# Hybrid two-layer decoder trunk on eight cores: FFN passes reordered around the GLA cores, norms and one attention output moved

## The chip, the cores and the metric

The program runs on all eight cores of one Trainium2 chip. Each core computes one of the eight sequences of the batch, and the cores exchange nothing. Engines of a core: PE (TensorE, matmuls and transposes), DVE (VectorE), ACT (ScalarE), POOL (GpSimd) and SP (SyncE, which here only starts DMAs). Each engine takes its instructions in program order. The metric is the device time of the slowest core, in microseconds (us).

## What is computed

`x` has 8 sequences of 4096 tokens of width 1024. Two layers, each of this form (from the reference):

```python
for i in range(DEPTH):                      # 2 layers
    g, w_in, w_down = ffn_pre[i]
    x = x + 0.5 * swiglu_ffn(rms_norm(x, g), w_in, w_down)     # hidden width 2816
    x = x + mixers[i](rms_norm(x, mix_norms[i]))               # 0: GLA, 1: differential attention
    g, w_in, w_down = ffn_post[i]
    x = x + 0.5 * swiglu_ffn(rms_norm(x, g), w_in, w_down)
return rms_norm(x, final_norm)

def swiglu_ffn(h, w_in, w_down):
    gate, up = jnp.split(h @ w_in, 2, axis=-1)
    return (jax.nn.silu(gate) * up) @ w_down
```

Gated linear attention (GLA) carries a state of 128 x 256 for each of 4 heads from chunk to chunk, so its groups of tokens run in order. Differential attention is causal: a group needs keys and values of all groups before it.

## The kernel before

**Groups.** The 4096 tokens are eight groups of 512 (`NG`), each of four blocks of 128 (`NS`). A group's `x` stands in one of two SBUF buffers `xt[0]`, `xt[1]`, and its normed, transposed copy in one of two buffers `hT`. Between stages `x` goes to DRAM (`xs`) and comes back.

**Stages of one group.** `ffn(0)` (layer 0, first FFN), `glaproj` (projections of GLA), `glacore` (chunks, state), `glaout` (output projection, adds to `xt`), `ffn(1)`; then `ffn(2)`, `dproj` (q, k, v of attention, kept in DRAM), `attention`, `attout`, `ffn(3)`. An FFN has a gate/up part (22 panels of 512 KB, each 16 matmuls of 512 columns) and a down part (8 sums over 22 matmuls; its 11 panels go into `wdn`). In traces `sb_ring` holds the panels of all other products, four at a time, and `sb_work` what is between stages.

**Order of work.** Stages are Python generators. `run(dense, side, every)` steps through a dense stage, and after each `every` us of nominal time takes one step of `side` (`prologue`: load `x`, then norm; `loads`: load `x` alone). With a credit per us of dense time it also takes steps of `mixq`, where a `glacore` or an `attention` waits: so these are spread over the matmuls of an FFN. `mix_drain` runs what is left of one, with nothing dense beside it. `sched(delay, ...)` puts a function into a list that `tick` runs when nominal time has come. Nominal times set the order alone.

**Norm.** `norm` issues a square on ACT (`norm_a`) and `rsqrt`, seven small operations on POOL; 4.4 us later DVE scales the block into one of two buffers `hb` (`norm_h`); 1.8 us later PE transposes it and DVE writes `hT` (`norm_t`). Its PSUM bank is one of three (5 to 7) that `next_d` hands out in turn, to matmuls as well.

**Weights.** They come as f32 (`wpan`), 164 panels. The first use of a panel fetches it through POOL's queue, cast to bf16 (`sb_ring<-wpan`, `sb_wdn<-wpan`); even panels are then stored as bf16 (`wbf`), odd ones only after a second such fetch (`save`). Panels not yet used are converted in the background: `bg_step` fetches one into the staging buffer `gf` and, at its next call, has SP store it. Every later use loads bf16 over SP's queue. `plan` is the list of panels in order of use; `ring_fill` keeps four ahead. On SP's queue stand, in program order, panel loads, loads and stores of `x`, and stores of converted panels; one that waits holds up those behind it.

**Before:** `ffn(0)` of group 0 and its projection come first. Then for each group g: `glacore(g)` beside `ffn(0)` of group g+1 (beside `ffn(2)` of group 0 at the end), `glaout(g)`, `glaproj(g+1)`, and `ffn(1)` of group g alone, with the load and norm of group g+2 as its side work. The norm behind an FFN's or output's end follows directly, block by block, as it becomes ready. The first use of `ffn(1)`'s panels comes before the background has converted them; `again` has its odd panels put at the head of the background list.

## Time and profile before

| | |
|---|---|
| runs | 6345.11, 6438.08, 6901.95 us (median 6438.08) |
| profiled execution | 6343.43 us; span of its slowest core 6342.4 us |
| spans of the cores | 6312.8 to 6342.4 us |
| PE busy | 92% of the span |
| DVE, ACT, POOL busy | 34%, 35%, 18% |
| mean granted clock of PE | 0.979 of 2.4 GHz |
| DMA | 1111.77 MB, mean 175 GB/s |

An engine is busy while an instruction of it runs; what a row gives as idle stands with the one that ended it. The granted clock has two levels, 1.2 and 2.4 GHz; a value between them in a stretch is a mean over both. The DMA share is the mean busy share of the core's 16 DMA engines.

### The profile page before, as it was taken

The page shows a single profiled execution, that of the slowest core. Times are in us where ns is not written, and L with a number is a line of the kernel's source. Part 1 is how long each engine was busy: PE and PEld are TensorE (multiplying, and loading weights), DVE is VectorE, ACT ScalarE, POOL GpSimd, SP SyncE. Part 2 cuts the span into 40 slices and gives each one's busy share as a digit, 9 for nine tenths or more (in the row PEclk, how much of TensorE's full clock was granted, in tenths as well). Part 3 has the DMA queues.
Part 4 walks back from the last instruction along what each step waited for, and adds up shares of the span by engine and source line. Part 5 has one row for each costly group of instructions (what it writes and reads, how often), then busy time and mean ns, then how long its engine had stood idle before and what let it go on. Part 6 is the DMA issues. An engine that isn't in the chain of part 4 may idle for free.

```text
span 6342.4 us, 105100 instructions; the slowest of 8 cores (6312.8 to 6342.4 us)
## 1 busy us (share of the span) xinstructions
PE 5811.9 (92%) x36763; PEld 3036.6 (48%) x37344; DVE 2174.4 (34%) x3458; ACT 2197.7 (35%) x3602; POOL 1163.0 (18%) x3276
## 2 busy tenths in 40 slices
PE   6877999999999999999999899998999999999998
PEld 2443454545454545454454545454554444444444
DVE  2432444444444444434333222222223222222223
ACT  1221121212222212222334445454554455445441
POOL 1121111111111111122131312121111211111111
PEclk9998999999999999999999999999999999999999
DMA  9689878787878454464546455453545434443343
GB/s 182 168 210 211 248 211 245 208 249 203 255 207 253 156 176 160 170 188 155 175 140 210 128 164 161 139 188 111 181 126 179 148 130 140 157 159 129 120 143 130
DMA packets 392001, 1111.77 MB, mean 175 GB/s; under 512 B 41775, under 2 KB 148672, under 8 KB 391488
## 3 DMA queue, kind: packets, MB, share of 16 engines
q1 hardware_dynamic: 361776, 1000.69, 47.5%
q0 software_dynamic: 28704, 103.87, 10.2%
q8 instruction: 312, 5.11, 0.3%
q14 instruction: 201, 1.65, 0.1%
q10 hardware_dynamic: 1008, 0.46, 0.0%
HBM read 1015.64 MB, written 193.07 MB: 191 GB/s over the span
## 4 chain that ended last, share of the span: by engine, by line
PE 71%; DMA 12%; ACT 5%; issue 5%; POOL 3%; DVE 3%; SPq 0%; POOLq 0%; ACTq 0%; DVEq 0%
PE ps_all L306 70%; DMA sb_gf<-wpan 4%; ACT sb_work L310 4%; DMA wbf<-sb_gf 2%; DMA sb_ring<-wpan 2%; POOL sb_rq L323 1%; DMA wbf<-sb_ring 1%; PE ps_all L492 1%; DMA sb_ring<-wbf 1%; ACT sb_junk L310 1%; DVE sb_xt L327 1%; DVE sb_hT L316 1%; DMA sb_wdn<-wpan 1%; POOL sb_work L316 1%; DVE sb_work L331 1%
## 5 line engine op out<-in xcount | busy, mean ns | idle before, releaser
L306 PE MATMUL ps_all<-sb_hT,sb_ring 128*128 128x512 bf16 x12395 | 2905.9, 385 | 162.7 <-DMA sb_ring<-wpan 83.1
L306 PEld LDWEIGHTS ps_all<-sb_hT,sb_ring 128*128 128x128 bf16 x12800 | 1232.0, 99 | 1530.6 <-issue 253.8
L310 ACT ACTIVATE sb_work<-ps_all 128x1024 bf16<-128x1024 f32 (+1 forms) x1248 | 1152.2, 923 | 908.7 <-PE ps_all L306 905.0
L306 PE MATMUL ps_all<-sb_wdn,sb_work 128*128 128x512 bf16 x5456 | 1262.1, 381 | 29.9 <-DMA sb_wdn<-wpan 11.3
L306 PE MATMUL ps_all<-sb_work 128*128 128x129 bf16 (+5 forms) x11136 | 1099.0, 254 | 179.9 <-ACT sb_work L310 154.9
L310 ACT ACTIVATE sb_sg<-ps_all 128x512 f32<-128x512 f32 x768 | 457.8, 597 | 2188.2 <-PE ps_all L306 2160.2
L327 DVE SCALAR_TENSOR_TENSOR sb_sg<-sb_sg,ps_all 128x512 f32<-128x512 f32 x768 | 528.1, 688 | 1645.0 <-ACT sb_sg L310 1643.1
L306 PEld LDWEIGHTS ps_all<-sb_work 128*128 128x128 bf16 (+1 forms) x11136 | 634.4, 97 | 853.7 <-issue 823.1
L306 PEld LDWEIGHTS ps_all<-sb_wdn,sb_work 128*128 128x128 bf16 x5632 | 539.7, 98 | 610.9 <-issue 33.4
L316 DVE TENSOR_TENSOR sb_work<-ps_all,sb_sg 128x512 bf16<-128x512 f32 x704 | 486.2, 691 | 515.2 <-PE ps_all L306 510.8
L310 ACT ACTIVATE sb_junk<-sb_xt 128x1024 bf16<-128x1024 f32 x224 | 236.3, 1055 | 602.8 <-DVE sb_xt L327 482.4
L327 DVE SCALAR_TENSOR_TENSOR sb_xt<-ps_all,sb_xt 128x512 f32<-128x512 f32 x256 | 176.7, 690 | 749.4 <-PE ps_all L306 743.3
L306 PE MATMUL ps_all<-sb_ring,sb_hT 128*128 128x256 bf16 x3072 | 362.7, 276 | 10.3 <-DMA sb_ring<-wpan 5.6
L323 POOL TENSOR_SCALAR sb_rq<-sb_ssq 128x1 f32<-128x1 f32 x224 | 43.2, 193 | 1736.9 <-ACT sb_junk L310 1731.1
L323 POOL TENSOR_SCALAR sb_rq<-sb_rq 128x1 int32<-128x1 int32 (+2 forms) x992 | 294.2, 297 | 171.3 <-POOL sb_rq L323 131.0
L306 PEld LDWEIGHTS ps_all<-sb_ring,sb_hT 128*128 128x128 bf16 x3072 | 298.8, 99 | 53.1 <-issue 16.9
L320 DVE TENSOR_SCALAR sb_hb<-sb_xt,sb_rstd 128x1024 bf16<-128x1024 f32 x192 | 146.5, 764 | 341.6 <-POOL sb_rstd L323 341.6
L316 DVE TENSOR_TENSOR sb_hT<-ps_all,sb_norms 128x1024 bf16<-128x1024 bf16 x192 | 234.0, 1219 | 67.3 <-PE ps_all L492 66.7
L306 PE MATMUL ps_all<-sb_ring,sb_work 128*128 128x256 bf16 x2048 | 239.3, 276 | 3.0 <-DVE sb_xt L316 2.0
L492 PE MATMUL ps_all<-sb_ident,sb_hb 128*128 128x128 bf16 x1536 | 124.4, 227 | 123.3 <-DVE sb_hb L320 91.4
L320 POOL TENSOR_SCALAR sb_small<-sb_small,sb_lams 128x4 f32<-128x4 f32 x64 | 20.8, 325 | 1180.5 <-DVE sb_small L957 1139.5
L173 POOL DMA_DIRECT2D sb_gf<-wpan x108 | 63.1, 585 | 900.0 <-DMA wbf<-sb_gf 768.4
(70 smaller groups left out, 2432.2 us busy)
## 6 DMA issues: line engine op xcount, KB each, us to landing
sb_ring<-wbf SPq DMA_DIRECT2D x893, 512.0 KB, 4.4
sb_wdn<-wbf SPq DMA_DIRECT2D x329, 512.0 KB, 5.6
xs<-sb_xt SPq DMA_DIRECT2D x124, 512.0 KB, 3.1
sb_xt<-xs SPq DMA_DIRECT2D x124, 512.0 KB, 5.9
sb_gf<-wpan POOLq DMA_DIRECT2D x108, 512.0 KB, 8.9
wbf<-sb_gf SPq DMA_DIRECT2D x108, 512.0 KB, 4.9
sb_work<-vcache SPq DMA_DIRECT2D x288, 130.0 KB, 4.3
sb_work<-kcache SPq DMA_DIRECT2D x288, 128.0 KB, 3.8
```

Source lines behind the costliest of these rows:

```text
L173: q.h.dma_start(out=o, in_=i).then_inc(sem, 16)
L306: k.op(PE, lambda: nc.tensor.matmul(out, lhsT=lhsT, rhs=rhs, start=start, stop=stop, skip_group_check=skip), reads=reads, writes=writes, i ...
L310: k.op(ACT, lambda: nc.scalar.activation(out=out, in_=in_, func=func, **kw), reads=reads, writes=writes)
L316: k.op(eng, lambda: eng.h.tensor_tensor(out=out, in0=in0, in1=in1, op=op), reads=reads, writes=writes)
L320: k.op(eng, lambda: eng.h.tensor_scalar(out=out, in0=in0, scalar1=s1, scalar2=None, op0=op0), reads=reads, writes=writes)
L323: k.op(eng, lambda: eng.h.tensor_scalar(out=out, in0=in0, scalar1=s1, scalar2=s2, op0=op0, op1=op1), reads=reads, writes=writes)
L327: k.op(eng, lambda: eng.h.scalar_tensor_tensor(out=out, in0=in0, scalar=scalar, in1=in1, op0=op0, op1=op1), reads=reads, writes=writes)
L331: k.op(DVE, lambda: nc.vector.tensor_copy(out=out, in_=in_), reads=reads, writes=writes)
L492: k.op(PE, lambda: nc.tensor.transpose(pt[:, kc, :], hb[q][:, kc * 128:(kc + 1) * 128], ident[:]), reads=[t_hb[q], t_ident], writes=[t_ban ...
```

## The change

1. `ffn(0)` now runs over groups 1 to 6 and then 0 (`F0_ORDER`), one behind the other, with nothing in `mixq`; the load of `x` and the norm of the next group are its side work. Only group 0, the last of them, is normed for GLA at its end. Background conversion starts after the second pass and covers the GLA panels too.
2. Then, for each group g, `glacore(g)` runs directly behind its projection, beside `ffn(0)` of group 7 (g = 0) or `ffn(1)` of group g-1. Its side work every 6.5 us: load `x` of the next group from `xs`, norm it for GLA, and then load `x` of group g for `glaout`. `ffn(2)` of group 0 and `ffn(1)` of group 7 follow alone, then `dproj(0)`, whose side work is the norm of group 1.
3. `glaout` norms with `lag=9.0`: scaling 9 us behind the square, transposes 4 us behind the scaling.
4. `attout(4)` stands behind `ffn(2)` of group 7 instead of group 6 (`ATT_OUT`).
5. `rsqrt` takes an engine; DVE does it in the first prologue and in the norm behind `attout(7)`.

The diff, cut (in `rsqrt` all operations take `eng=eng`; the lambda constants only move):

```diff
-    def rsqrt(dst, src, c0, n, inv_n, reads, t_dst):
+    def rsqrt(dst, src, c0, n, inv_n, reads, t_dst, eng=POOL):
...
-    again = set(range(P_FFN, 2 * P_FFN))
+    again = set()
...
-    def norm(b, s, h, n_idx):
-        norm_a(b, s)
+    def norm(b, s, h, n_idx, lag=4.4, eng=POOL):
+        norm_a(b, s, eng)
 
         def f():
             q = norm_h(b, s)
-            hb_open[q] = sched(1.8, ("h", h), lambda: norm_t(q, h, s, n_idx))
-        sched(4.4, ("h", h), f)
+            hb_open[q] = sched(1.8 if lag < 5 else 4.0, ("h", h), lambda: norm_t(q, h, s, n_idx))
+        sched(lag, ("h", h), f)
...
     def glaout(g, b, hn, n_idx):
...
-                           lambda s: G["t_vv"][s], b, g, hn, n_idx)
+                           lambda s: G["t_vv"][s], b, g, hn, n_idx, lag=9.0)
...
     def attout(g, b, hn=None, n_idx=None, store=True):
...
-                           lambda s: t_ao, b, g, hn, n_idx, store=store)
+                           lambda s: t_ao, b, g, hn, n_idx, store=store, eng=DVE)
...
-    pro = prologue(0, 0, "x", 0, 0)
+    pro = prologue(0, 1, "x", 0, 0, DVE)
...
+    ATT_OUT = {2: 0, 3: 1, 4: 2, 5: 3, 7: 4}
+    F0_ORDER = [1, 2, 3, 4, 5, 6, 0, 7]
...
-    P, Q = 0, 1
-    bx = 0
-    run(ffn(0, 0, bx, P, Q, 1, store="xs"))
...
-    pro = prologue(1 - bx, 1, "x", P, 0)
-    run(glaproj(0, Q), side=pro, every=4.0)
-    bg += GO + FALL[1] + FALL[2] + DIFF_ORDER + DO + FALL[3]
-    bx = 1
+    b = 0
+    for n in range(7):
+        run(ffn(0, F0_ORDER[n], b, b, b if n == 6 else None, 1, store="xs"),
+            side=prologue(1 - b, F0_ORDER[n + 1], "x", 1 - b, 0))
...
+        if n == 1:
+            bg += GLA_ORDER + GO + FALL[1] + FALL[2] + DIFF_ORDER + DO + FALL[3]
+        b = 1 - b
+    v, Q, P = b, 1 - b, b
+    run(glaproj(0, Q))
...
+    for g in range(NG):
+        mixq.append((glacore(g), ("gla", g), None))
+        mstate["rate"], mstate["credit"] = 0.24, 1.0
+        nxt = (g + 1, 1) if g + 1 < NG else (0, 3)
+        side = chain(prologue(1 - v, nxt[0], "xs", Q, nxt[1]), loads(1 - v, g))
+        if g == 0:
+            run(ffn(0, F0_ORDER[7], v, P, store="xs"), side=side, every=6.5)
+        else:
+            run(ffn(1, g - 1, v, P, store="xs"), side=side, every=6.5)
+        mix_drain(("gla", g))
+        v = 1 - v
+        run(glaout(g, v, P, 2))
+        if g + 1 < NG:
+            run(glaproj(g + 1, Q))
...
-    for g in range(NG):
-        more = g + 1 < NG
-        mixq.append((glacore(g), ("gla", g), None))
-        mstate["rate"], mstate["credit"] = 0.24, 1.0
-        ld = loads(1 - bx, g)
-        if more:
-            run(ffn(0, g + 1, bx, P, Q, 1, store="xs"), side=ld, every=24.0)
-        else:
-            run(ffn(2, 0, bx, P, Q, 4, store="xs"), side=ld, every=24.0)
...
-        run(ffn(1, g, bo, P, store="xs"), side=side)
-        P, Q = Q, P
+    run(ffn(2, 0, 1 - v, Q, Q, 4, store="xs"), side=loads(1 - v, 0))
+    run(ffn(1, 7, v, P, store="xs"))
...
+    run(dproj(0, Q), side=prologue(1 - v, 1, "xs", P, 3), every=4.0)
...
-        out = g - 2 if 2 <= g <= 6 else None
+        out = ATT_OUT.get(g)
```

The counts of DMAs move with it: f32 fetches for use 90 before and 49 now, through the staging buffer 108 and 131, loads of `x` from `xs` 124 and 156.

POOL's queue, where `ffn(1)` runs for the first time (group 0). `sb_gf` is the staging buffer, `sb_ring` and `sb_wdn` are the panels that the pass uses. Before:

```order
L173 DMA sb_ring<-wpan 128x2048 x4
L173 DMA sb_gf<-wpan 128x2048
L173 DMA sb_ring<-wpan 128x2048 x2
L173 DMA sb_wdn<-wpan 128x2048
L173 DMA sb_ring<-wpan 128x2048 x2
L173 DMA sb_wdn<-wpan 128x2048
L173 DMA sb_gf<-wpan 128x2048
L173 DMA sb_ring<-wpan 128x2048 x2
L173 DMA sb_wdn<-wpan 128x2048
L173 DMA sb_ring<-wpan 128x2048 x2
```

Now, in the same pass, between the small operations of a norm (`sb_rq`, `sb_rstd`) and the copies of the GLA state (`sb_Sbf`):

```order
L323 TENSOR_SCALAR sb_rstd<-sb_rq 128x1
L173 DMA sb_gf<-wpan 128x2048
L768 CAST sb_Sbf<-sb_Sst 128x256 x2
L323 TENSOR_SCALAR sb_rq<-sb_ssq 128x1
L323 TENSOR_SCALAR sb_rq<-sb_rq 128x1
L320 TENSOR_SCALAR sb_rq<-sb_rq 128x1
L323 TENSOR_SCALAR sb_rq<-sb_rq 128x1 x3
L323 TENSOR_SCALAR sb_rstd<-sb_rq 128x1
L768 CAST sb_Sbf<-sb_Sst 128x256 x2
```

The pass fetches no f32 panel for its own use any more; the norm's operations and the core's stand on one queue with the conversion.

SP's queue in the gate/up part of the pass beside `glacore(1)`. Before (`ffn(0)` of group 2):

```order
L173 DMA sb_wdn<-wbf 128x2048
L173 DMA wbf<-sb_gf 128x2048
L173 DMA sb_ring<-wbf 128x2048 x2
L173 DMA sb_wdn<-wbf 128x2048
L173 DMA sb_ring<-wbf 128x2048
L173 DMA sb_xt<-xs 128x1024
L173 DMA sb_ring<-wbf 128x2048
L173 DMA sb_wdn<-wbf 128x2048
L173 DMA wbf<-sb_gf 128x2048
```

Now (`ffn(1)` of group 0):

```order
L173 DMA wbf<-sb_gf 128x2048
L173 DMA sb_ring<-wbf 128x2048 x2
L173 DMA sb_xt<-xs 128x1024
L173 DMA sb_wdn<-wbf 128x2048
L173 DMA sb_ring<-wbf 128x2048 x2
L173 DMA sb_xt<-xs 128x1024
L173 DMA sb_wdn<-wbf 128x2048
L173 DMA wbf<-sb_gf 128x2048
L173 DMA sb_ring<-wbf 128x2048 x2
L173 DMA sb_xt<-xs 128x1024
L173 DMA sb_wdn<-wbf 128x2048
```

Loads of `x` stand closer together, and there are eight in the pass instead of four, six of them in its gate/up part.

PE at the start of a GLA projection (`sb_glr`: the gate's matmuls; `sb_hb`: transposes of the norm behind `glaout`). Before:

```order
L306 MATMUL ps_all<-sb_ring,sb_hT 128x256 x16
L306 MATMUL ps_all<-sb_wg2b,sb_glr 128x512
L492 MATMUL ps_all<-sb_ident,sb_hb 128x128 x8
L306 MATMUL ps_all<-sb_ring,sb_hT 128x256 x16
L306 MATMUL ps_all<-sb_wg2b,sb_glr 128x512
L492 MATMUL ps_all<-sb_ident,sb_hb 128x128 x8
```

Now:

```order
L306 MATMUL ps_all<-sb_ring,sb_hT 128x256 x16
L306 MATMUL ps_all<-sb_wg2b,sb_glr 128x512
L492 MATMUL ps_all<-sb_ident,sb_hb 128x128 x8
L306 MATMUL ps_all<-sb_ring,sb_hT 128x256 x16
L492 MATMUL ps_all<-sb_ident,sb_hb 128x128 x8
L306 MATMUL ps_all<-sb_ring,sb_hT 128x256 x32
L492 MATMUL ps_all<-sb_ident,sb_hb 128x128 x8
L306 MATMUL ps_all<-sb_ring,sb_hT 128x256 x16
L492 MATMUL ps_all<-sb_ident,sb_hb 128x128 x8
```

The gate matmul in the second of these rows is the first of four before and the last of four now: the transposes have moved behind all four.

## Rows read from the trace of the kernel before

The windows are cut where PE goes from one stage to the next. A row by windows has its bounds, its length, the busy time and count of instructions of PE, PEld (weight loads), DVE, ACT and POOL, the granted clock, the DMA share and GB/s. A row of a timeline has start, length, engine, line, operation, and in brackets the idle time before it with what ended it. A row of a group has busy time and mean ns of one, then idle time. A row of waits has who waits for what: us in total, times, the longest.

**Rows 1.** Page: the chain that ended last, by engine.

```profile
PE 71%; DMA 12%; ACT 5%; issue 5%; POOL 3%; DVE 3%; SPq 0%; POOLq 0%; ACTq 0%; DVEq 0%
```

**Rows 2.** By windows: FFN alone; FFN beside GLA core; both without conversion.

```profile
2170.50:2286.20 115.70, 115.12 (x550) 53.42 (x560) 42.70 (x60) 17.28 (x30) 7.38 (x28) 1.00 0.52 187
2286.20:2411.50 125.30, 123.63 (x653) 61.33 (x665) 61.86 (x110) 29.59 (x68) 21.14 (x81) 1.00 0.49 173
```

**Rows 3.** By windows: first pass, first projection, second pass, first ffn(1).

```profile
15.40:194.50 179.10, 134.46 (x565) 58.35 (x577) 49.70 (x72) 19.20 (x35) 28.65 (x75) 0.91 0.85 174
194.50:257.10 62.60, 53.47 (x394) 36.61 (x396) 29.23 (x45) 25.17 (x42) 14.28 (x38) 0.93 0.73 169
257.10:436.40 179.30, 137.88 (x658) 64.20 (x672) 62.74 (x110) 29.59 (x68) 33.04 (x103) 0.89 0.82 209
509.80:692.90 183.10, 133.53 (x551) 56.76 (x561) 42.80 (x60) 17.28 (x30) 24.45 (x60) 0.89 0.92 210
```

**Rows 4.** By windows, with conversion: two passes beside GLA core, two alone.

```profile
692.90:818.80 125.90, 123.76 (x653) 61.24 (x665) 62.08 (x110) 29.60 (x68) 25.48 (x89) 1.00 0.83 243
1974.70:2100.10 125.40, 123.72 (x652) 61.11 (x664) 61.85 (x110) 29.60 (x68) 23.86 (x86) 1.00 0.72 219
888.90:1014.80 125.90, 117.67 (x550) 53.52 (x560) 42.80 (x60) 17.28 (x30) 12.32 (x37) 0.99 0.88 247
1852.50:1974.70 122.20, 116.21 (x550) 52.80 (x560) 42.70 (x60) 17.28 (x30) 11.67 (x36) 1.00 0.87 253
```

**Rows 5.** By windows: gate/up parts of passes in rows 2 to 4.

```profile
257.10:385.30 128.20, 94.62 (x435) 43.19 (x445) 46.52 (x84) 22.21 (x52) 21.61 (x64) 0.87 0.83 202
1974.70:2057.30 82.60, 82.13 (x428) 40.57 (x436) 45.55 (x84) 22.22 (x52) 14.24 (x50) 1.00 0.94 278
888.90:975.40 86.50, 79.23 (x371) 35.94 (x376) 35.24 (x50) 17.28 (x30) 8.27 (x26) 0.98 0.99 282
2170.50:2247.80 77.30, 76.93 (x371) 35.78 (x377) 35.25 (x50) 17.28 (x30) 7.38 (x28) 1.00 0.71 252
2286.20:2368.80 82.60, 82.13 (x429) 40.64 (x436) 45.59 (x84) 22.22 (x52) 11.52 (x45) 1.00 0.66 227
```

**Rows 6.** By windows: attention projections 0 and 1.

```profile
2735.90:2782.40 46.50, 43.95 (x288) 26.66 (x289) 13.00 (x17) 11.15 (x20) 6.35 (x22) 1.00 0.72 204
3057.50:3108.10 50.60, 45.52 (x286) 27.59 (x288) 14.22 (x19) 14.81 (x26) 9.88 (x35) 0.96 0.72 211
```

**Rows 7.** By windows: last GLA projection; timeline inside the third one.

```profile
2426.20:2480.40 54.20, 48.80 (x395) 35.56 (x397) 28.76 (x45) 22.72 (x38) 6.58 (x21) 1.00 0.36 126
...
841.41 0.43 DVE L331 CAST sb_work<-sb_work 128x512 bf16<-128x512 f32 x1 [3.40 <-ACT sb_work L310]
842.55 1.22 DVE L316 TENSOR_TENSOR sb_hT<-ps_all,sb_norms 128x1024 bf16<-128x1024 bf16 x1
...
843.92 0.61 PE L492 MATMUL ps_all<-sb_ident,sb_hb 128*128 128x128 bf16 x8 [2.77 <-DVE sb_hT L316]
```

**Rows 8.** By windows: drain, FFN with 76 attention steps; timeline inside the drain.

```profile
4411.80:4438.00 26.20, 17.52 (x145) 10.50 (x146) 1.98 (x2) 16.20 (x23) 5.62 (x18) 0.74 0.16 47
4534.10:4723.50 189.40, 179.68 (x1264) 88.20 (x1288) 48.69 (x79) 93.81 (x139) 31.83 (x81) 1.00 0.42 136
...
4427.56 0.95 PE L306 MATMUL ps_all<-sb_work 64*128 64x512 bf16 x10 [0.71 <-ACT sb_work L310]
```

**Rows 9.** Timeline of PE behind attention output 7; a small operation of DVE.

```profile
6208.06 1.01 PE L492 MATMUL ps_all<-sb_ident,sb_hb 128*128 128x128 bf16 x8 [2.59 <-DVE sb_hb L320]
...
6214.45 1.01 PE L492 MATMUL ps_all<-sb_ident,sb_hb 128*128 128x128 bf16 x8 [2.18 <-DVE sb_hb L320]
...
L331 DVE COPY sb_dec<-sb_work 128x4 f32<-128x4 f32 x32 | 5.3, 165 | 0.0
```

**Rows 10.** SP's waits: gate/up part alone; beside the core.

```profile
SPq L127 <- DMA sb_gf<-wpan: 32.3, 5, 9.9
...
SPq L127 <- DMA sb_gf<-wpan: 13.8, 4, 5.6
```

88 lines of the change are left out of this document (41 added, 47 removed).

## The prediction, made before the changed kernel was run

> **What bounds the kernel now.** I read the summary and its chain first: PE works for 92% of the span of 6342.4 us, and the chain that ended last is 71% PE and 12% DMA [rows 1]. PE's work is fixed, so a gain can only come from the time in which it waits or runs at the lower clock. The table by windows, cut where PE goes from one stage to the next, shows where that is. A feed-forward network (FFN) pass over one group of 512 tokens costs 115.7 us alone and 125.3 us with the cores of gated linear attention (GLA) beside it, when its weights come as bf16 [rows 2]. Three passes that fetch f32 panels themselves cost 179.1, 179.3 and 183.1 us; their clock of 0.89 to 0.91 says that PE was partly at the lower of its two levels there, after its waits [rows 3]. Five passes beside GLA cores (125.9 to 125.4, sum 627.6) show no cost of the conversion in the background; four passes alone with it (125.9 to 122.2, sum 498.4) are 9 us longer than without [rows 4]. The gate/up part explains it: with conversion the DMA engines are busy for 0.94 of 82.6 us beside the cores, and for 0.99 of 86.5 us without them, where PE alone needs 77.3 [rows 5]. So a pass is bound by DMA as soon as its transfers need about the time of PE.
>
> **The change, part by part.** *Eight passes alone.* Before: 179.1 + 183.1 + 498.4 + 2 x 115.7 = 1092. After, the first is the cold one again, with four more loads of x, 6 us if all are on its path; the norm that was exposed at its end moves to the seventh pass. 179 and, for that norm, 6 later. The second fetches 16 f32 panels again, as the 179.3 us pass did, but without conversion. The old gate/up part held 0.83 x 128.2 = 106 us of DMA work. Its five conversions go: a mixed part holds 0.94 x 82.6 = 77.6 us with and 0.66 x 82.6 = 54.5 without them [rows 5], 4.6 each, 23 us. Two more loads of x come, at 54.5 us over 22 + 11 panels and 3 loads, 1.5 each. That leaves 86 us. Between 86 (no holes) and 86/0.83 = 104 I take 98, near the upper end, since SP still waits for f32 panels with bf16 loads queued behind; with 44 us of down projection (51 there, 38 in a pass that waits for nothing) the pass is 142. Five passes with conversion follow, at the mean of the four above, 124.6, then the exposed norm. The second layer's first FFN on group 0 now stands alone, 115.7. Sum 1065.7: **-26**.
>
> *Eight passes beside GLA cores.* Before: 179.3 + 627.6 + 2 x 125.3 = 1057.5. After, all have bf16 weights: the first use of the second network's panels now lies behind their conversion. Seven run with conversion (131 panels go that way, 108 before, and it ends later). Each loads x twice: six of the eight loads fall into gate/up where three did. Demand is 77.6 + 3 x 1.5 = 82.1 us in 82.6, so 0.99. At 0.94 nothing stretches; the passes alone ask for 0.71 x 77.3 + 23 = 78 us in 77.3, so 1.01, and stretch by 7 to 9. Bounds 0 and 8.2 (their mean 85.5); I take 4, under the straight line, since a queue hurts late. A wait of 1 us at the end norms goes. On POOL the norms of the next group stand between the core's own normalisations: four chains of 3.2 us [rows 9], each begun 5.8 us of the planner's time ahead of its user, so I count nothing, at most 1 us. The core now follows its projection at once; PE still has eight matmuls of the FFN to do while DVE makes the last product: nothing. So 7 x 128.5 + 124.3 = 1024: **-34**.
>
> *Eight GLA projections.* Before: 62.6 to 54.2, sum 453.6 [rows 3, 7]. The first two lose their f32 fetch. In the others PE waits 2.77 us at a transpose: DVE stands at a cast that waits for ACT's logarithm, with the write of hT queued behind, which holds one of three rotating banks [rows 7]. The later norm puts the transposes behind the last gate matmul, with their input ready. Late next is the last such cast, which may still hold a bank for some 1.4 us. Gain between 0 and 5.4, all the waiting in the last projection (54.2 less 48.8 busy); I take 3, near the one wait whose cause shows: seven at 52.4 and the first, without norms, at 52: **-35**.
>
> *Turn to the second layer.* The first attention projection gets norms from a side prologue like the second one, 50.6 instead of 46.5: **+4** [rows 6]. The first attention only moves from one FFN to the next.
>
> *Attention output 4.* The drain of 26.2 us runs 14 attention steps with no FFN beside them, at a mean clock of 0.74, PE waiting for each exponential [rows 8]. They go into later passes, where 76 of them cost 189.4 - 115.7 us, 0.97 each: 13.6. **-13**. The two attention projections around it swap who follows an FFN directly: nothing.
>
> *End.* Attention 7 ends 14 steps later; its output then waits for POOL's last normalisation: +2. The norm behind that output runs on DVE. PE waits 2.59 to 2.18 us for the blocks, with 3.2 us from one to the next (6.39 for two), POOL's chain; DVE's nearest small operation takes 0.165 us, seven of them with gaps under 2.3 [rows 9]. From 0 to 8, I take 4. **-2**. At the start the same move gains nothing, as that pass waits for DMA anyway.
>
> With the tenths, -26.3 - 33.7 - 34.8 + 4.1 - 12.6 - 2.0 = -105.3 on an execution of 6343.4 us (span 6342.4 and 1 us around it): 6238. The fastest run shown is 6345, the median 6438; it holds slower executions, which this sum doesn't describe.
>
> **Rivals.** *A, the second load of x stays hidden.* Then the mixed passes don't stretch: -28, 6210. For it: 0.94 there without any stall; SP waits for the staging panel only 13.8 us in that part, 32.3 in a part alone [rows 10]. Against: parts alone stall at 0.99. The Trainium skill, page "DMA: Bandwidth & Descriptors", section Specifications, puts the limit of HBM for one core at about 358 GB/s. By it the mixed part (278 GB/s, 19 more with the loads) would keep room and 6210 would hold; here the engines are 0.99 busy at 282 GB/s, so the trace doesn't agree that 358 is within reach.
>
> *B, it saturates.* Seven passes stretch by 8.2 as the ones alone do: +29, 6267. For it: everything that loads weights stands on SP's queue behind those waits for the staging panel, and the eight loads of x now too.
>
> *C, the moved norms only move the wait.* DVE holds the bank behind the products of the output gate instead. Projections then gain nothing but their f32 fetch: +21, 6259.
>
> *D, slower.* Seven first FFNs in a row have no projection between them in which DMA could catch up. If SP's waits stack up as in the part of 128.2 us, five parts go from 85.5 to 128: +213, 6451, slower than before. It decides from 21 us of loss in each of the five, where the 105 us are eaten. Against: FFN followed FFN before as well (183.1, then 125.9 [rows 3, 4]), and the down part moves little.
>
> That the f32 fetch isn't avoided can be left out: in the changed program's order, 49 panels instead of 90 are fetched as f32 for use, all in the first two passes.
>
> **How the numbers follow.** Forecast 0.45, A 0.25, B 0.17, C 0.08, D 0.05. The forecast by itself: 6238 +- 25 (second pass 130 to 148, passes alone 122.2 to 125.9). All bounds together run from 6163 (mixed -28, second pass -12, projections -17, five passes -12, first -6) to 6308 (+29, +6, +21, +8, +6). A with two thirds of the other lows reaches 6180, B with two thirds of the other highs 6295; outside are 2 in 10. The limit of 2%, about what a measurement of this kernel tells from no change, is 6217 and 6470. Faster by over 2%: most of A (0.20) and the low end of the forecast (0.11), 0.31. Slower by over 2%: part of D, 0.03.
>
> **What would show it.** Right: mixed passes at 124 to 130 us from the first one on, the second pass at 130 to 148, five passes alone at 122 to 127, projections at 51 to 53 with no wait over 1.5 us at a transpose. Wrong: mixed gate/up parts over 87 us, one of the five over 130, a wait for DVE at the core's first transposes behind a projection, or attention that drains elsewhere.

## The result, and the profile after

The changed kernel took 6255.17, 6267.39 and 6268.47 us, the kernel before 6345.11 and 6354.40 us; the ratio is 0.9864 with a 95% interval of 0.9832 to 0.9897, 1.4% faster. In other executions of either kernel, which the medians over all runs (6267.93 and 6396.24) hold too, a die's clock was lowered for a time, and nothing is read from them below but cores and stages at the full clock. The profiled execution has a span of 6253.8 us where the one before has 6342.4: 88.6 us less, where 105.3 were forecast.

The chain that ended last, by engine, from the page of the changed kernel [rows 1 before]:

```profile
PE 75%; DMA 10%; ACT 5%; issue 4%; DVE 3%; POOL 2%; SPq 0%; POOLq 0%; DVEq 0%; ACTq 0%
```

By windows (columns as ahead of the prediction): the first three passes; two passes beside GLA cores; the last of those, all but without conversion (one panel); a GLA projection; the fifth of the last FFNs (of group 4).

```profile
23.80:194.30 170.50, 135.98 (x583) 59.32 (x584) 48.13 (x65) 17.28 (x30) 24.17 (x58) 0.90 0.84 176
194.30:342.20 147.90, 126.04 (x561) 55.46 (x560) 44.15 (x67) 17.38 (x31) 15.31 (x43) 0.90 0.78 206
342.20:465.40 123.20, 116.95 (x562) 53.07 (x561) 42.67 (x60) 17.28 (x30) 11.67 (x36) 1.00 0.83 242
1215.10:1342.70 127.60, 125.61 (x673) 61.21 (x672) 63.21 (x112) 30.20 (x70) 27.80 (x96) 1.00 0.85 261
1412.50:1547.70 135.20, 127.90 (x674) 62.43 (x673) 63.27 (x112) 30.31 (x70) 28.16 (x97) 0.97 0.85 247
2395.50:2521.50 126.00, 124.98 (x674) 61.59 (x672) 63.26 (x112) 30.20 (x70) 23.53 (x89) 1.00 0.59 201
1562.00:1612.50 50.50, 48.86 (x397) 35.50 (x397) 28.99 (x45) 22.35 (x38) 7.77 (x25) 1.00 0.65 188
5505.60:5716.40 210.80, 188.34 (x1323) 92.12 (x1324) 55.67 (x81) 96.86 (x130) 33.73 (x99) 0.95 0.40 133
```

The passes alone came out as forecast, the projections better (50.5 us, where the last six took 54.2 to 56.6, the very last one 54.2 [rows 7]). The seven passes beside cores with conversion take 133.0, 127.6, 135.2, 127.7, 132.6, 130.3 and 133.3 us: longer than before, 125.3 to 125.9 [rows 4]. The eighth takes 126.0 as against 125.3 [rows 2]. And a pass at the end, behind attention output 6, takes 210.8 where 197.9 stood. Term by term, cut where PE goes from stage to stage:

| term of the sum | forecast | measured |
|---|---|---|
| eight passes alone, with the start of the kernel | -26.3 | -22.9 |
| eight passes beside GLA cores | -33.7 | -11.8 |
| eight GLA projections | -34.8 | -43.9 |
| eight GLA outputs | 0 | -3.2 |
| turn to the second layer (both attention projections, two FFNs between) | +4.1 | -0.8 |
| ffn(2) of groups 2 to 5, with what lies between | 0 | -4.1 |
| from ffn(2) of group 6 to attention output 7 (output 4 moved) | -10.6 | -6.6 |
| attention output 7 and the last FFN | -4 | +5.1 |
| all (the stages' rounding makes the last tenths) | -105.3 | -88.6 |

The row without an edit in it (-4.1) is the noise of such a table: in eleven runs of the experiments, whose edits leave these stages alone but for kept panels, they took 1109.5 to 1117.6 us, 1108.8 in this one and 1112.9 in the kernel before. The table holds the slowest core of either execution. By the medians of all eight cores the other rows come out within 4.2 us of it, and the row of output 4, too, is in the noise: the stretch takes 1955.8 to 1964.8 us on the cores before and 1954.5 to 1961.4 now, medians 2.9 apart.

**Where the passes beside cores wait.** By windows, the gate/up part of three of them and of one pass alone:

```profile
1215.10:1302.50 87.40, 85.41 (x469) 41.90 (x468) 52.60 (x92) 26.38 (x60) 22.29 (x78) 1.00 0.94 282
1412.50:1506.50 94.00, 87.54 (x470) 43.15 (x469) 52.67 (x92) 26.49 (x60) 22.13 (x78) 0.96 0.87 257
2395.50:2481.30 85.80, 84.78 (x469) 42.31 (x468) 52.66 (x92) 26.38 (x60) 19.71 (x74) 1.00 0.76 255
465.40:549.40 84.00, 79.41 (x377) 36.01 (x376) 35.19 (x50) 17.28 (x30) 10.09 (x33) 0.98 0.95 278
```

In the third of these rows only one panel is converted, and the part takes 85.8 us with PE at work for 84.8. The others are 1.6 to 8.2 us longer. In the long one PE stands once for 4.74 us for a weight panel. Its timeline there, PE first, then SP; the time to landing, in us at the end of the row, of the panel issued at 1435.84; and by windows the 4.7 us behind the wait:

```profile
1448.29 3.57 PE L306 MATMUL ps_all<-sb_hT,sb_ring 128*128 128x512 bf16 x8 [4.74 <-DMA sb_ring<-wbf]
...
1425.06 0.32 SPq L173 DMA_DIRECT2D sb_ring<-wbf  x1
1433.64 0.32 SPq L173 DMA_DIRECT2D wbf<-sb_gf  x1
...
1435.84 1.12 SPq L173 DMA_DIRECT2D sb_ring<-wbf  x2
...
1439.30 0.38 SPq L173 DMA_DIRECT2D sb_xt<-xs  x1
1448.31 0.32 SPq L173 DMA_DIRECT2D wbf<-sb_gf  x1
...
sb_ring<-wbf SPq DMA_DIRECT2D x1, 512.0 KB, 12.2
...
1448.30:1453.00 4.70, 4.70 (x19) 2.38 (x20) 0.34 (x1) 0.79 (x2) 0.00 (x0) 0.50 1.02 374
```

Twice SP issues nothing for over 8 us: it stands at the store of a converted panel, whose f32 fetch has not landed, and what comes next is queued behind. The second of these stands, up to 1448.31, is not what PE waited for. The panel that ends PE's wait was issued before it, at 1435.84, behind the first stand (up to 1433.64), and then took 12.2 us to land, at 1448.05, where the median of its part is 6.5. When PE goes on, the granted clock is 0.50, the lower of its two levels, for 4.7 us: the wait is paid one and a half times. So two causes could make these passes long, and this one wait has something of both: the order on SP's queue, or simply more DMA than fits beside PE. The first three experiments weigh them.

### The profile page after: what moved, and what is told of

Read it like the earlier page. It is cut to its first block, busy times and chain, and to the rows that moved or that the text cites. A ratio compares the mean times of both kernels' runs of the same rounds, so it can differ in the third digit from the quotient of the medians.

```text
span 6253.8 us, 105765 instructions; the slowest of 8 cores (6217.0 to 6253.8 us)
## 1 busy us (share of the span) xinstructions
PE 5823.3 (93%) x37344; PEld 3025.0 (48%) x37344; DVE 2178.5 (35%) x3514; ACT 2189.9 (35%) x3602; POOL 1131.1 (18%) x3202
## 4 chain that ended last, share of the span: by engine, by line
PE 75%; DMA 10%; ACT 5%; issue 4%; DVE 3%; POOL 2%; SPq 0%; POOLq 0%; DVEq 0%; ACTq 0%
PE ps_all L306 74%; ACT sb_work L310 3%; DMA sb_ring<-wbf 3%; DMA sb_gf<-wpan 2%; DMA sb_ring<-wpan 2%; PE ps_all L492 1%; DMA wbf<-sb_ring 1%; DMA sb_wdn<-wbf 1%; POOL sb_rq L323 1%; DMA wbf<-sb_gf 1%; DVE sb_hT L316 1%; ACT sb_junk L310 1%; DVE sb_work L331 1%; POOL sb_work L316 1%; DVE sb_xt L327 1%
## 5 line engine op out<-in xcount | busy, mean ns | idle before, releaser
L306 PE MATMUL ps_all<-sb_hT,sb_ring 128*128 128x512 bf16 x12800 | 2957.1, 384 | 124.2 <-DMA sb_ring<-wpan 47.6
L306 PE MATMUL ps_all<-sb_wdn,sb_work 128*128 128x512 bf16 x5632 | 1285.3, 381 | 10.4 <-DMA sb_wdn<-wbf 6.2
L323 POOL TENSOR_SCALAR sb_rq<-sb_rq 128x1 int32<-128x1 int32 (+2 forms) x960 | 278.8, 290 | 165.4 <-POOL sb_rq L323 126.9
```

The source lines that it names most:

```text
L306: k.op(PE, lambda: nc.tensor.matmul(out, lhsT=lhsT, rhs=rhs, start=start, stop=stop, skip_group_check=skip), reads=reads, writes=writes, i ...
L323: k.op(eng, lambda: eng.h.tensor_scalar(out=out, in0=in0, scalar1=s1, scalar2=s2, op0=op0, op1=op1), reads=reads, writes=writes)
```

## Experiments

In the texts on record, "the fourth of the last FFNs" is the one with the 8.58 us wait: ffn(3) of group 4, the fifth by count.

**1. The store later behind its fetch.** Between the two kernels something else had changed that neither the diff nor the prediction speaks of: one call in a fixed rhythm of 3.5, 10.5, 3.5, ... us fetches, the next one stores, and which of the two gaps lies between a fetch and its store depends on where the conversion starts. From the orders: 10.5 to 12 us of nominal time before (from the second pass beside a core on), 3.5 to 4 after. The edit gives the later store back:

```diff
-                if mstate["nbg"] % 4 in (0, 3):
+                if mstate["nbg"] % 4 == (3 if bg_wait else 0):
                     bg_step()
```

> The changed kernel, with one edit to the background conversion: a panel's store from the staging buffer stands 10.5 to 12 us of nominal time behind its fetch instead of 3.5 to 4; the same 131 panels, the same rate, the same loads. Theory S (a queue that stands): in the changed kernel SP reaches the store when its fetch is only 3.5 us old and stands there, with the weight panels of PE queued behind; SP waits for the staging buffer 26 to 41 us in each mixed gate/up part there, 13.8 to 22.3 in the kernel before, where the store stood 10.5 to 12 us behind. S expects these waits to fall under 22 us, the seven mixed passes with conversion from a mean of 131.4 us to 126 to 128.5, and about 20 to 35 us less in all: ratio to the kernel before about 0.982. Theory D (DMA time): the transfers of a mixed gate/up part need 82 us of the engines' time beside 85 us of PE, whatever the order: mixed passes stay at 130 to 133, the time within 8 us of the changed kernel's 6255 to 6268. For the five passes alone (123.1 to 124.5 us) both expect little, as the kernel before took 122.2 to 126.3 for them with the later store.

Measured: 6234.84 us in the profiled execution. The seven passes took 134.3, 130.2, 128.7, 133.6, 130.5, 126.8 and 127.6 us, 911.7 instead of 919.7: 8 less (11 by the medians of eight cores), not 20 to 35. Another 8 of the difference stand in the second pass (139.9), where nothing is converted yet, so that they are chance. By windows two of the gate/up parts, and SP's waits in the second of them:

```profile
1400.10:1488.50 88.40, 85.07 (x469) 42.16 (x468) 52.90 (x92) 26.36 (x60) 23.09 (x79) 1.00 0.97 286
1593.50:1686.90 93.40, 87.32 (x469) 42.91 (x468) 52.71 (x92) 26.37 (x60) 22.13 (x78) 0.96 0.91 269
...
SPq L127 <- DMA sb_gf<-wpan: 15.0, 3, 6.2
```

SP's waits for the staging buffer fell about as S expected, from 26.2 to 41.0 us in the seven parts to 15.0 to 25.1 in six of them (36.1 in the first). But the part with the shortest wait, the second row, is the longest of the seven, as long as the part of 94.0 us above, where SP waited 35.7. SP's waits are a small part of the cause at most.

**2. No loads of x.** The second loads were what the change had added to these passes; here all eight are left out, so that norm and output work on what stands in the buffer, and the early store stays.

```diff
+    def prologue(b, g, src, h, n_idx, eng=POOL, skip=False):
...
+            if not skip:
+                load_x(b, g, s, src)
...
-        side = chain(prologue(1 - v, nxt[0], "xs", Q, nxt[1]), loads(1 - v, g))
+        side = prologue(1 - v, nxt[0], "xs", Q, nxt[1], skip=True)
```

> The changed kernel without the eight loads of x in each of the eight passes beside a GLA core; so it computes with a stale x there. Everything else, the early store of converted panels too, stays. Theory D (DMA time): six loads of 1.5 us of all engines leave each gate/up part, its demand falls from 82 to 73 us, far under PE's 85: the seven mixed passes fall from a mean of 131.4 to about 126, -38 us, and PE no longer waits for a panel over 1 us. Theory S (SP stands at the early store): the waits for the staging buffer stay over 20 us in each part; only what the fetch gains in speed from an emptier DMA comes back: mixed passes at 128 to 130, -10 to -25 us.

Measured: 6227.04 us (another run 6263.49); the seven passes at 127.3, 126.8, 127.8, 126.0, 128.1, 126.0, 126.0, a mean of 126.9, 31.7 us less in all. The third of them by windows (gate/up part), and SP's waits in it:

```profile
1408.10:1495.20 87.10, 84.54 (x461) 42.19 (x469) 52.75 (x92) 26.39 (x60) 22.15 (x78) 1.00 0.84 247
...
SPq L127 <- DMA sb_gf<-wpan: 39.0, 5, 9.7
```

SP waits for the staging buffer as long as ever, 39.0 us, and PE loses almost nothing. Experiments 1 and 2 are opposite cases: short waits on the queue with long passes, long waits with short passes. What decides in the main is how much has to be moved while PE needs 85 us. The moved bytes (GB/s times length) say the same: 24.2 to 24.6 MB in the parts of 94.0 and 87.4 us of the changed kernel, 21.5 MB here.

**3. The loads of x farther apart.**

```diff
-            run(ffn(0, F0_ORDER[7], v, P, store="xs"), side=side, every=6.5)
+            run(ffn(0, F0_ORDER[7], v, P, store="xs"), side=side, every=9.5)
...
-            run(ffn(1, g - 1, v, P, store="xs"), side=side, every=6.5)
+            run(ffn(1, g - 1, v, P, store="xs"), side=side, every=9.5)
```

> The changed kernel with the steps of the side work in the passes beside a GLA core every 9.5 us of nominal time instead of 6.5, so that the eight loads of x spread over the whole pass: four of them in the gate/up part instead of six. Nothing is left out. Theory D (DMA time): demand in the gate/up part falls by two loads, 3 us, from 82 to 79; as the run without any load (9 us less) took 31.7 us off the seven passes, this takes 10 to 18 off them. Rival, the loads hurt where they follow one another closely: with more room between them 20 to 30 us come back. Rival, it is not the gate/up part: the three or four loads that now lie in the down part delay attention there or the next stage, and nothing comes back.

Measured: 6267.43 us, nothing gained. The seven passes took 912.7 us, 7 less, and GLA outputs rose by as much: four of them to 15.7, 16.3, 15.7 and 16.4 us. PE in one of these, by the timeline:

```profile
1749.58 5.40 PE L306 MATMUL ps_all<-sb_ring,sb_work 128*128 128x256 bf16 x48 [1.87 <-DVE sb_xt L316]
```

PE waits there for the addition to x, 1.87 us; that x itself arrives late for it is likely, since its loads are the last thing moved, but the row doesn't show it. Two loads fewer in the gate/up part gave 1 us a pass, under the 1.4 to 2.6 that D expected; so the count in that part alone does not give the size. The share times the length of these parts, the work that the DMA engines do in them, fell from 82.2 us to 80.9 in the mean, not by the 3 that D counted.

**4. The down panels kept.** D says that any transfer taken out of these parts helps as much. The change itself makes the largest one superfluous: passes of one FFN now follow one another, and 11 down panels are loaded again into the same place of SBUF in each.

```diff
+    wd_holds = [None]
     def ffn(fi, g, b, h, hn=None, n_idx=None, store=None):
+        held = wd_holds[0] == fi
+        wd_holds[0] = fi
...
-            if c % 2 == 0:
+            if c % 2 == 0 and not held:
```

> The changed kernel, which no longer loads the 11 panels of a down part again when they are still in SBUF from the pass before: 6 of the 32 FFN passes load them. The early store of converted panels, the rate of the conversion and the loads of x stay as in the changed kernel. Theory D (DMA time): 11 panels of 1.5 us less in a gate/up part, so its demand falls from 82 to 66 us beside the cores and from 78 to 62 alone, far under PE's 85 and 77. The seven mixed passes go from a mean of 131.4 to 126 to 127.5 (-28 to -38), the four middle passes alone from 123.1 to 124.5 each to 115.5 to 118 (-25 to -32), the second pass from 147.9 to 125 to 138. In all -65 to -90: about 6165 to 6195, ratio to the kernel before 0.972 to 0.977. Rival (the one SP queue, whatever the load): SP still stands 20 to 40 us in each part for the staging buffer; passes fall by less than a third of that, time 6235 or more.

Measured, on cores 0 to 3: spans of 6163.4 to 6184.9 us. On the slowest of them the seven passes took 128.8, 132.2, 127.1, 126.0, 127.7, 126.0, 126.0 (893.8, -25.9), the four middle passes alone 118.9, 116.2, 115.7, 115.7 (466.5, -27.9), the second pass 131.2 (-16.7). That is D's forecast, a little short of its low end beside the cores. By windows on that core: one gate/up part alone, then the second and the third beside a core:

```profile
559.70:637.10 77.40, 77.40 (x378) 35.84 (x377) 35.28 (x50) 17.28 (x30) 10.08 (x33) 1.00 0.83 238
1159.40:1250.00 90.60, 85.58 (x470) 41.86 (x469) 52.79 (x92) 26.38 (x60) 22.55 (x78) 1.00 0.90 264
1357.30:1444.30 87.00, 85.14 (x470) 42.27 (x469) 52.77 (x92) 26.38 (x60) 22.14 (x78) 1.00 0.75 212
```

A pass alone, with conversion, now waits for nothing. The part that still stretches most is the second row, ffn(1) of group 0: the only one of the seven that has to load new down panels, and the only one with a DMA share of 0.90. That speaks for D, though on the other three cores this pass takes 128.1 to 129.2 us, little more than the first of the seven (127.4 to 128.4).

**5. The lag of the norm behind a GLA output undone.**

```diff
-                           lambda s: G["t_vv"][s], b, g, hn, n_idx, lag=9.0)
+                           lambda s: G["t_vv"][s], b, g, hn, n_idx)
```

> The changed kernel with the norm behind a GLA output at 4.4 and 1.8 us again instead of 9 and 4. In the changed kernel the GLA projections 2 to 8 take 50.5 us (one 55.5), 1.6 of it waiting; in the kernel before 54.2 to 56.6 with 5.1 to 6.7 waiting. If the moved norm alone is the cause (the prediction's theory: DVE stands at a cast with the write of a transposed block behind it, and a bank stays held): projections 2 to 8 are back at 54 to 57 us, with a wait of 2.5 to 3 us at a transpose, in all +28 to +40 us. If more than half of the gain came from something else, say the bf16 panels that no longer need saving, they stay at 50 to 53.

Measured, in the second to the seventh projection: 55.6, 56.7, 59.5, 55.3, 54.6 and 57.1 us, where the changed kernel takes 50.6, 55.5, 50.5, 50.6, 50.5, 50.5: 30.6 us in six. PE in the fifth, by its timeline:

```profile
1791.87 0.61 PE L492 MATMUL ps_all<-sb_ident,sb_hb 128*128 128x128 bf16 x8 [2.78 <-DVE sb_hT L316]
1799.94 0.61 PE L492 MATMUL ps_all<-sb_ident,sb_hb 128*128 128x128 bf16 x8 [1.22 <-DVE sb_hT L316]
```

Both waits at transposes are back, the 2.78 us of before [rows 7] and a second one of 1.22 to 1.56, and with them a mean clock of 0.97 in five of the six. The lag alone makes this gain.

**6. The norm behind attention output 7.** PE at the end of that output and ahead of the last FFN in the changed kernel, by the timeline [rows 9 before]; then DVE between two additions of the output:

```profile
6092.23 15.70 PE L306 MATMUL ps_all<-sb_ring,sb_work 128*128 128x256 bf16 x128 [0.82 <-ACT sb_work L313]
6115.97 1.01 PE L492 MATMUL ps_all<-sb_ident,sb_hb 128*128 128x128 bf16 x8 [8.03 <-DVE sb_hb L320]
6128.09 2.29 PE L306 MATMUL ps_all<-sb_hT,sb_ring 128*128 128x512 bf16 x5 [1.48 <-DVE sb_hT L316]
...
6106.83 0.68 DVE L316 TENSOR_TENSOR sb_xt<-ps_all,sb_xt 128x512 f32<-128x512 f32 x1
6108.86 0.15 DVE L323 TENSOR_SCALAR sb_rq<-sb_ssq 128x1 f32<-128x1 f32 x1 [1.35 <-ACT sb_junk L310]
6111.05 0.68 DVE L316 TENSOR_TENSOR sb_xt<-ps_all,sb_xt 128x512 f32<-128x512 f32 x1
```

PE has done all products at 6107.9 and stands 8.03 us. From one addition to the next DVE needs 4.22 us, though its seven operations are short: the chain begins with a wait of 1.35 us for ACT's square of the same block, and the addition that would let ACT begin on the next block stands behind the chain. On POOL a block takes 3.2 us [rows 9], and the additions run ahead. The edit:

```diff
-                           lambda s: t_ao, b, g, hn, n_idx, store=store, eng=DVE)
+                           lambda s: t_ao, b, g, hn, n_idx, store=store)
```

> The changed kernel with the rsqrt of the norm behind attention output 7 back on POOL; nothing else. In the changed kernel PE stands 8.03 us behind that output's last matmul and 20.2 us pass from there to the first matmul of the last FFN (13.3 in the kernel before), while DVE stands 1.35 us at each block for ACT's square and has the addition of the next block queued behind. Theory DVE: this in-order wait costs 7 us; POOL's chain of 3.2 us a block brings them back: 13 to 14 us for that stretch, time -6 to -8. Rival: the stretch is long because attention 7 ends later, close ahead of the output; then POOL has its last normalisation ahead of the norm, and the stretch stays at 19 to 21 us or grows.

Measured: output and last FFN together 153.3 us, where seven runs with the chain on DVE have 161.6 to 162.4. PE behind the output:

```profile
6117.73 15.80 PE L306 MATMUL ps_all<-sb_ring,sb_work 128*128 128x256 bf16 x128 [0.82 <-ACT sb_work L313]
6134.32 0.61 PE L492 MATMUL ps_all<-sb_ident,sb_hb 128*128 128x128 bf16 x8 [0.79 <-DVE sb_hb L320]
```

The 8.03 us are 0.79. The whole took 6258.07 to 6272.09 us, no less than the changed kernel: the two first passes took 329.5 us on this core, 318.4 there, and hide it (in runs with the same code for them their sum varies from 310 to 332). So this gain is shown for its stage, not for the whole.

**7. Attention output 4 moved back.**

```diff
-    ATT_OUT = {2: 0, 3: 1, 4: 2, 5: 3, 7: 4}
+    ATT_OUT = {2: 0, 3: 1, 4: 2, 5: 3, 6: 4}
```

> The changed kernel with attention output 4 back behind the second layer's first FFN of group 6, so that 14 attention steps run again with no FFN beside them; nothing else. By the sum of the prediction the move is worth 12.6 us: this kernel would be that much slower than the changed one (about 6270 to 6280). By the profile of the changed kernel the drain of 26.2 us went, but from there to the end the other stages rose by 29 us: 16.4 for the steps in the pass ahead of attention output 7, 12.9 in the fourth of the last FFNs, where PE waits 8.58 us at its start for a norm that stands behind attention's normalisation on POOL. Theory shift: that wait comes with the shift of all later attention by 14 steps; undone, it is gone (1 to 2 us at that start), the drain is back at 24 to 28 us, and the whole is within 6 us of the changed kernel. Rival: that wait comes from something else in the change and stays; then this kernel is 10 to 14 us slower than the changed one.

Measured: 6263.05 us in its fastest run. From ffn(2) of group 6 to attention output 7 four cores of its profile ran at the clock of the other runs; they took 1954.6 to 1962.5 us, median 1958.9, where the eight cores of the changed kernel take 1954.5 to 1961.4, median 1958.3. So the move gives nothing that these runs can tell, where 10.6 us were forecast, and theory shift held. By windows the drain, and ffn(3) of group 4; then PE at the start of the latter:

```profile
4755.20:4781.50 26.30, 17.57 (x145) 10.74 (x146) 1.98 (x2) 16.21 (x23) 5.79 (x18) 0.74 0.15 46
5965.90:6163.50 197.60, 185.08 (x1313) 90.44 (x1314) 56.07 (x84) 95.11 (x129) 28.23 (x81) 0.98 0.44 141
...
5967.68 1.01 PE L492 MATMUL ps_all<-sb_ident,sb_hb 128*128 128x128 bf16 x8 [1.19 <-DVE sb_hb L320]
```

The drain of 26.3 us is back, and the 210.8 us of that FFN are 197.6 again, its first wait 1.19. In the changed kernel POOL shows what stands there, ahead of PE's wait:

```profile
5504.69 0.19 POOL L323 TENSOR_SCALAR sb_rq<-sb_small 128x4 f32<-128x4 f32 x1
5509.01 1.04 POOL L316 TENSOR_TENSOR sb_work<-sb_work,sb_small 128x512 f32<-128x512 f32 x1
5510.19 1.09 POOL L316 TENSOR_TENSOR sb_work<-sb_work,sb_dgout 128x512 bf16<-128x512 f32 x1
5511.37 0.19 POOL L323 TENSOR_SCALAR sb_rq<-sb_ssq 128x1 f32<-128x1 f32 x1
...
5515.21 1.01 PE L492 MATMUL ps_all<-sb_ident,sb_hb 128*128 128x128 bf16 x8 [8.58 <-DVE sb_hb L320]
```

A normalisation of attention 7 (`sb_small`, 5504.69 to 5511.3) stands ahead of the last block's chain (`sb_ssq`, 5511.37). All attention after the moved output runs 14 steps later, and so this one met this norm: with the output moved back the wait is gone.

**8. That norm on DVE** (with the down panels kept, and behind output 7 only the last block's chain on DVE, which is the kernel of experiment 10, e9 in the texts on record):

```diff
-                do_attout(out, side=prologue(cur["b"], nxt, "xs", 1 - P, 5))
+                do_attout(out, side=prologue(cur["b"], nxt, "xs", 1 - P, 5, DVE))
```

> The kernel of run e9 with the rsqrt of the norms that are side work of attention outputs 5 and 6 on DVE instead of POOL. In the changed kernel one of these norms stands behind attention's normalisation on POOL, and PE waits 8.58 us for it at the start of the fourth of the last FFNs, at a mean clock of 0.953. Theory POOL (that place in the queue is the cost): this wait falls to 1 to 3 us, that FFN from 210 to 198 to 201, in all -8 to -12 against e9. Rival DVE (as behind attention output 7): DVE stands for ACT's squares, which stand behind the exponentials on ACT, while the additions of the output wait behind it and PE finds no free bank; then attention outputs 5 and 6 rise from 25.7 and 28.1 to over 32 and the gain is lost.

Measured: 6175.82 and 6185.82 us, ratio 0.9728 (0.9662 to 0.9795), like experiment 10. By windows ffn(3) of group 4 and attention output 5, here and then in experiment 10:

```profile
5441.90:5645.10 203.20, 187.83 (x1323) 92.00 (x1324) 55.61 (x81) 96.86 (x130) 28.93 (x82) 0.97 0.33 107
4804.80:4835.00 30.20, 23.90 (x226) 17.93 (x223) 16.21 (x47) 14.14 (x20) 1.81 (x7) 0.94 0.67 216
```

```profile
5437.70:5648.90 211.20, 187.02 (x1300) 92.30 (x1325) 55.74 (x81) 96.86 (x130) 33.76 (x99) 0.95 0.32 102
4805.20:4830.30 25.10, 22.22 (x227) 17.26 (x224) 11.06 (x19) 14.26 (x20) 8.58 (x30) 1.00 0.73 238
```

The place in POOL's queue was the cost: 8.0 us come back (203.2, where 198 to 201 were expected), and of PE's wait of 8.7 there 1.19 is left. Beside output 5 the same edit costs 5.1. Both theories hold, each at one of the two places, and the time of the whole shows no gain.

**9. Attention steps faster** (0.69 instead of 0.66 per us through the last FFNs, to move the meeting away; with the two edits of experiment 10):

> The changed kernel with three edits: the down panels are kept from pass to pass as in the run e5; behind attention output 7 only the last block's rsqrt is on DVE, the other three on POOL; and from the last FFNs on attention steps come at 0.69 per us instead of 0.66, so that attention runs some 13 steps ahead of the changed kernel and its normalisations fall elsewhere. Theory DVE (above): the way from that output's last matmul to the first one of the last FFN falls from 20.2 us to 10 to 13. Theory shift: PE's 8.58 us at the start of the fourth of the last FFNs fall to 1 to 2, and 12 us come back there. With e5's part (-65 to -90) the sum is -85 to -115: 6140 to 6180, ratio 0.968 to 0.975. Rival: the faster attention steps wait for ACT's exponentials, or another normalisation meets another norm; then the stages from there on rise by as much as the wait gives back, and only e5's part and 8 us are left.

Measured: 6199.56 us in its fastest run, 6260.96 in another. From the first of the last FFNs up to attention output 7 it took 1415.6 us instead of 1407.3, although the pass that waited fell from 210.8 to 203.9. PE's waits for ACT in that stretch, here and then in the changed kernel (us in total, times, longest):

```profile
PE ps_all L306 <- ACT sb_work L310: 83.0, 112, 2.3
```

```profile
PE ps_all L306 <- ACT sb_work L310: 65.1, 86, 2.8
```

18 us more of waiting for the exponentials, and of the 12 us that were to come back 7 did: the rival held.

**10. Towards a better version.** The kept panels, and behind output 7 three chains on POOL and one on DVE (`eng if s == NS - 1 else POOL`), with the changed kernel itself as a control on the same chip:

> The changed kernel with two edits: the down panels kept from pass to pass (run e5), and behind attention output 7 the rsqrt of the first three blocks on POOL, of the last on DVE (run e8). Attention steps stay at 0.69's predecessor, 0.66 per us, since at 0.69 the stages from the first of the last FFNs to the end rose by 9.6 us without attention output 7. From the single stages: e5's core that was slowest on the undisturbed die took 6184.9 us, and e8's last stages 156.8 us where the changed kernel's take 162.8: 6175 to 6190 in all, ratio to the kernel before 0.972 to 0.977, faster than the changed kernel by 65 to 80 us. Rival: without the waits of the first layer the slowest core is one that meets other delays, in the two first passes with f32 panels; then 6195 to 6210.

> The changed kernel itself, to be compared with the two on the same chip. 6250 to 6270 us, ratio to the kernel before 0.983 to 0.990; by stages as before: seven passes beside the cores with conversion at 127 to 136 us, the fourth of the last FFNs at 208 to 212 us with a wait of 8 to 9 us at its start.

Measured: 6176.27 and 6180.96 us, ratio 0.9725 (0.9665 to 0.9784); the control 6252.60, 6269.11 and 6276.14 us, 0.9873 (0.981 to 0.9935). So the kept panels and the norm make the changed kernel about 1.4% faster again. Output 7 and last FFN took 155.0 us, no better than all on POOL (153.3 in experiment 6, 155.0 in the next run).

**11. The last version:** panels kept, all chains behind output 7 on POOL, the norm beside output 6 alone on DVE.

> The changed kernel with three edits that the runs so far point to: the down panels kept from pass to pass; all rsqrt behind attention output 7 on POOL (in run e9, with the last block on DVE, output and last FFN took 155.0 us, in run e3, all on POOL, 153.3); and the rsqrt of the norms beside attention output 6 alone on DVE (in run e10 this took PE's wait of 8.7 us at the start of the fourth of the last FFNs away, 211.2 to 203.2 us, but beside output 5 it cost 5.1). Expected by these stages: 6179.9 of e9 less 1.7 and 8: spans of 6150 to 6172, time 6165 to 6177, ratio to the kernel before 0.970 to 0.975. Rival: the two first passes, which differ by some 10 us from run to run, hide it: within 6 us of e9 and e10 (6176).

Measured: 6165.13 and 6172.80 us in its two fastest runs; in the profile spans of 6158.3 to 6176.4 us on cores 0 to 3, ffn(3) of group 4 at 203.1 to 203.4, output 5 at 25.2. 6165.13 is the fastest single run of all, but no interval was had, so that it beats experiment 10 isn't shown by the time, only by these stages.

## Why the prediction was right or wrong

**Sign and place were right, the time only within the wide range**: the kernel is 1.4% faster, and the gain lies in the first passes and projections. The time forecast (6238) lies 17 to 30 us under the measured ones. Of these 6255 is inside the forecast's own +- 25. 6267 and 6268 lie above it, beside rival B's 6267, and inside the range from 6180 to 6295. Part of the gap is that the sum was made from one execution (6343.4), as it said, where others took 6345.1 and 6354.4. No experiment undoes the new order as a whole: what it gives by itself is read from the stages alone.

**Passes beside the GLA cores: the step that failed most.** The step is "I take 4, under the straight line": the stretch of a pass was read from the ratio of its DMA work to PE's time. The forecast had -33.7 us for these eight passes; -11.8 was measured. The prediction's own sign of being wrong, "mixed gate/up parts over 87 us", came in all seven (87.4 to 94.0 us). The demand was right: 82.1 us of the DMA engines were forecast, and the parts of 87.4 and 94.0 us hold 0.94 x 87.4 = 82.2 and 0.87 x 94.0 = 81.8. Two sizes were off. The pass without conversion is 126.0 us, not 124.3: eight transposes more stand in it, which stood in the GLA outputs before (these fell from 14.7 to 14.3 us), and the wait of 0.99 us at its end did go, but one of 0.96 for DVE came in its middle; eight passes by 1.7 are 13.6 us. And the stretch is not 4.2 us but 37.7/7 = 5.4. Together 13.6 + 8.3 = 21.9 us: the difference between -33.7 and -11.8.

The ratio gave even less than was taken. By the new order all 32 transposes of a norm stand in the gate/up part, which takes 85.8 us without conversion, not 82.6; so the demand is 0.96 of it, and the prediction's straight line gives 2 to 3 us. What the line left out shows in two ways. A wait of 4.74 us was followed by 4.7 us at the lower clock. And at the same 82 us of DMA work every other pass is long: by the medians of eight cores the seven take 131.4, 128.2, 133.0, 127.2, 132.1, 127.4 and 132.8 us, in the control of experiment 10 132.7, 128.5, 132.5, 127.5, 132.4, 127.7 and 131.7. So the amount of work alone does not set the length; that it counts where in a pass the transfers fall is likely, but not shown. Over the runs, much less DMA work comes with shorter parts, but not in step: in the mean of the seven 86.0 us of work with 89.8 us of length in experiment 1, 82.2 with 90.7 in the changed kernel, 80.9 with 89.1 in experiment 3, 74.6 with 86.6 in experiment 2, 70.2 with 87.3 in experiment 4.

**Rival A** (hidden) fails by the passes themselves, which stretch. The 297 GB/s that it asked for do not decide it: the slowest cores' gate/up parts stay at 292 or less, but single parts on other cores reach 297 (experiment 1, core 0: 87.2 us). And the prediction read that column too simply. Three rows of the page of the changed kernel, what was moved, by one queue, and at the memory:

```profile
DMA packets 399922, 1140.62 MB, mean 182 GB/s; under 512 B 42655, under 2 KB 149552, under 8 KB 399408
q0 software_dynamic: 26112, 94.43, 9.3%
HBM read 1035.04 MB, written 193.07 MB: 196 GB/s over the span
```

HBM moved 1228 MB, 87 more than the DMA's count; the queue that casts f32 panels counts 94 MB. So a fetch is counted at its bf16 size and reads twice that. The part of 88.4 us in experiment 1 had six such fetches: by an estimate from these rows, 286 GB/s and 6 x 0.524 MB / 88.4 us = 36 more, 322 GB/s at a share of 0.97. The Trainium skill, "DMA: Bandwidth & Descriptors", Specifications, puts a core's limit at about 358 GB/s. By that rule the mixed parts would still have had room, with 278 + 19 and 32 of uncounted reads (five fetches in 82.6 us), an estimate of 329, and they stretched all the same. The 322 come within about a tenth of that figure, nearer than the prediction's 282 said. **Rival B** had the passes nearly right (132.5 us forecast, 131.4 in the mean), but of that the stretch is 5.4, not 8.2, and it gave the cause as SP's waits for the staging panel; experiments 1 and 2 show that these waits are not the main cause.

**Passes alone: right.** The second pass took 147.9 us (range 130 to 148, taken 142), the five behind it with the exposed norm 624.0 (629 forecast), ffn(2) of group 0 118.2, with 24 transposes more than the 115.7 us pass that stood for it.

**GLA projections: right cause, too small.** Experiment 5 shows the cause that the prediction named. Taken were 3 us a projection, "near the one wait whose cause shows"; the second wait (1.22 to 1.56) went too, and the lower clock behind the first: 5.1 us each. Rival C did not come; one wait of 1.15 us for DVE remained. One projection of the eight still took 55.5 us.

**Attention output 4: a gain that did not come.** The drain of 26 us went, but the pass ahead of output 7 grew by some 17 us for 128 of the 144 matmuls, more than the 13.6 that all were to cost. What failed is that the sum lets only the moved steps change: a shift of 14 steps in a list that is issued by nominal time moves every later normalisation on POOL against every norm, and one now meets one (8.58 us, and a clock of 0.95 in a pass 12.9 us longer). The gain is within the noise, not 10.6.

**The norm on DVE: the wrong sign.** The bounds were "from 0 to 8", the gain taken 4; it costs 6.6 to 9.1 (161.6 to 162.4 us against 153.3 and 155.0). The price of the operations was right (0.15 us). The step that failed is that nothing was asked about what stands behind the first of them: an in-order wait for ACT, with the addition that feeds ACT queued behind.

## What to carry to other kernels

Where two transfers share a limit, first ask which of them need not be made: keeping panels that the new order had made reusable gave some 60 to 70 us more, where the whole reordering had given 89. An operation that is cheap on another engine is not cheap there if it begins with a wait: look at what is queued behind it. And a step moved in a list that is ordered by nominal time shifts all that follows it; the stages behind it have to be read too, not only the place that was cut.

## What the runs showed of the hardware

SP's waits mattered less than expected: in experiment 2 SP stood 39.0 of 87.1 us at the stores from the staging buffer, and PE hardly noticed, with four panels ahead, though the panels took as long to land (6.7 us in the median, 6.5 in the part with the wait of 4.74). The GB/s of a window hides half of what a casting fetch reads, so parts with and without conversion can't be compared by it: busy time per counted MB is 0.97 x 88.4 / 25.3 = 3.4 us in the part of 88.4 us of experiment 1, 0.71 x 77.3 / 19.5 = 2.8 in a part without conversion [rows 5]. A chain of small operations took longer on the engine where each of them is shorter: 4.22 us a block on DVE, 3.2 on POOL. Still open is what makes every other pass beside the cores long, and why the two first passes differ by some 20 us from run to run.
